# A two-layer transformer trunk: six of twelve modulation units move from a TensorE product to a VectorE sum

### What does this kernel compute?

```python
sc, scc = silu(c), silu(c_ctx)                 # one for latents, one for context
for l in range(2):
    mod_x = sc  @ w_mod[l] + b_mod[l]          # w_mod[l]: 1024 x 6144
    mod_c = scc @ w_mod[l] + b_mod[l]
    sh1, sc1, g1, sh2, sc2, g2 = split(mod, 6) # for x and for ctx
    h = x * (1 + sc1) + sh1
    y = mixer(h)       # layer 0: windowed + neighbourhood attention; layer 1: differential attention
    x = layernorm(alpha * x + g1 * y)
    h = x * (1 + sc2) + sh2
    x = layernorm(alpha * x + g2 * ffn(h))     # layer 0: SwiGLU; layer 1: top-2-of-8 expert SwiGLU
```

### Which lines change?

Units 2, 3, 8, 9, 10 and 11 (`SUMMED`) no longer go through `mod_chunk`. VectorE multiplies each chunk's two 1024-wide slices by the conditioning value of the partition and adds them into an accumulator (`mod_products`), for units 2 and 3 once for each of the two conditioning vectors; TensorE then adds the 128 partitions of the accumulator with a column of ones (`mod_reduce`). Units 2 and 3 are summed during layer 0's input projection, 8 and 9 during FFN down, 10 and 11 during layer 1's input projection. Units 4 to 7 stay on `mod_chunk`, one chunk in a group of the attention where there were two. The loads follow. In the head modulation chunk 3 is loaded before weight chunk 0, the first two weight chunks are split in halves, and `w_in_ab` is stored so that each of its chunks is contiguous for every partition.

```diff
-MOD_PRE, MOD_ATT, MOD_DOWN = 2, 7, 2
-MOD_LAST = MOD_PRE + MOD_ATT + MOD_DOWN
+MOD_PRE, MOD_ATT0, MOD_ATT = 2, 4, 4
+SUMMED = (2, 3, 8, 9, 10, 11)
...
+        def summed_at(part, step):
+
+            steps = {"in": {i: [4 * 2 + i - 1] for i in range(1, 9)},
+                     "down": {1: [32], 2: [33], 3: [34, 35], 4: [36, 37], 5: [38, 39]},
+                     "in1": {3: [40], 4: [41], 5: [42], 6: [43], 7: [44], 8: [45], 9: [46, 47]}}
+            return steps[part].get(step, [])
...
-        for part in (("mod", 0), ("mod", 1), ("mod", 2), ("weight", 0), ("mod", 3), ("weight", 1),
+        for part in (("mod", 0), ("mod", 1), ("mod", 2), ("mod", 3), ("weight", 0), ("weight", 1),
                      ("mod", 4), ("mod", 5), ("mod", 6), ("mod", 7)):
...
+            def mod_reduce(u):
+
+                bank, at = mod_place(u)
+                pe.wait_ge(s_modsum, SUMMED.index(u) + 1)
+                pe.wait_ge(s_modrow, u)
+                for lane in mod_lanes(u):
+                    one = CN[:, C_ONE + lane * LANE:C_ONE + (lane + 1) * LANE]
+                    for j in range(4):
+                        last = mm(PS[j * LANE:(j + 1) * LANE, bank, at:at + 256], one,
+                                  mod_sum(u, lane)[:, j * 256:(j + 1) * 256],
+                                  start=lane == 0, stop=lane == len(mod_lanes(u)) - 1)
+                last.then_inc(s_modred, 1)
...
                 for i in range(2):
                     scores(i, *gs[i], (0, 1))
-                    mod_chunk(MQ * MOD_PRE + 1 + i)
+                    mod_chunk(MQ * MOD_ATT0 + i)
                     scores(i, *gs[i], (2, 3))
...
-                    if 1 <= i < 2 * MOD_ATT - 1:
-                        mod_chunk(MQ * MOD_PRE + 2 * i + 2)
+                    if i == 0:
+                        mod_chunk(MQ * MOD_ATT0 + 2)
                     turn(i, b, g, 0)
                     turn(i, b, g, 1)
-                    if i < 2 * MOD_ATT - 1:
-                        mod_chunk(MQ * MOD_PRE + 2 * i + 3)
+                    if i < MQ * MOD_ATT - 3:
+                        mod_chunk(MQ * MOD_ATT0 + i + 3)
...
-                    if 1 <= i <= 2 * MOD_DOWN:
+                    if i == 3:
                         pe.wait_ge(s_gate, 8)
-                        for n in range(2):
-                            mod_chunk(MQ * (MOD_PRE + MOD_ATT) + 2 * (i - 1) + n)
-                    if i in (DU + 2, DU + 3):
+                        mod_reduce(8)
+                    if i == 4:
+                        mod_columns(8)
+                    if i == DU + 2:
                         pe.wait_ge(s_yread, y_read[1] + 3)
-                        for n in range(2):
-                            mod_chunk(MQ * MOD_LAST + 2 * (i - DU - 2) + n)
...
+            def mod_products(part, step):
+
+                for m in summed_at(part, step):
+                    u, q = divmod(m, MQ)
+                    w = raw("mod", m).rearrange("p (k n) -> p k n", k=2)
+                    if q == 0:
+                        dve.wait_ge(s_silu, 2)
+                        if u < MOD_ATT0:
+                            dve.wait_ge(s_modred, SUMMED.index(u))
+                        elif u < 10:
+                            dve.wait_ge(s_prod, NPROD)
+                    dve.wait_ge(*landed("mod", m))
+                    for k in range(2):
+                        for lane in mod_lanes(u):
+                            acc, s = mod_sum(u, lane), ST[:, 2 * q + k, lane:lane + 1]
+                            if (q, k) == (0, 0):
+                                last = v.tensor_scalar(acc, w[:, k, :], s, None, ALU.mult)
+                            else:
+                                last = v.scalar_tensor_tensor(acc, w[:, k, :], s, acc, ALU.mult, ALU.add)
+                            if (k, lane) != (1, mod_lanes(u)[-1]):
+                                link(last)
+                    last.then_inc(s_modused, 1)
...
-            split(1)
             mod_columns(0)
             dve.wait_ge(s_modc, 1)
             dve.wait_ge(s_xt, 4)
-            first_split(0)
-            split(2)
+            first_split(0, (0,))
+            first_lo(0, 0, s_hihalf, s_lohalf)
+            first_split(0, (1, 2, 3))
+            first_lo(1, 0, s_hihalf, s_lohalf)
+            first_lo(0, 1, s_hi, s_lo)
+            first_lo(1, 1, s_hi, s_lo)
```

More of the change, by code:

```diff
@@ L67 @@
 C_ID, C_MA, C_MB, C_COS, C_SIN, C_IOTA = 0, 128, 640, 704, 960, 1216
-C_ALL = 1224
+C_ONE, LANES_ONE = 1224, 64
+C_ALL = C_ONE + LANES_ONE
 NS = 3
@@ L107, in shape_constants @@
     cn[:, C_IOTA:C_IOTA + 8] = np.arange(8, dtype=np.float32)
+    for lane in range(2):
+        cn[:, C_ONE + lane * LANE + lane] = 1.0
     return cn
@@ L186, in trunk @@
         SX = sb("SX", [P, 4, 512], F32, 80 * K)
+        SW = sb("SW", [P, 4, 512], F32, 96 * K)
+        MSUM0 = sb("MSUM0", [P, 2, D], F32, R0 + 66 * K)
+        MSUM1 = sb("MSUM1", [P, 2, D], F32, 32 * K)
+        MSUM2 = sb("MSUM2", [P, 2, D], F32, R0 + 60 * K)
+        ROWS0 = sb("ROWS0", [P, 2, 2, P], F32, R0 + 80 * K)
+        ROWS1 = sb("ROWS1", [P, 2, P], F32, R0 + 56 * K)
         PT = sb("PT", [P, 2, 512], F32, R0 + 74 * K)
@@ L358, in mod_row @@
                 return ROWS_PRE[:, u, 0:256].rearrange("p (h q) -> p h q", h=2)
+            if u < MOD_ATT0:
+                return ROWS0[:, u % 2, :, :]
+            if u >= 10:
+                return ROWS1[:, :, :]
             return ROWS_AT[:, 4 + u % 2 * 2:6 + u % 2 * 2, TOK - P:TOK]
@@ L372, in column_place, with mod_sum, mod_lanes @@
                 return 2 + u, 0
-            if u < MOD_PRE + MOD_ATT:
-                return 6, 0
-            return (2 + u % 2, 0) if u < MOD_LAST else (6, 0)
+            return {8: 2}.get(u, 6), 0
+        def mod_sum(u, lane):
+            if u < MOD_ATT0:
+                return MSUM0[:, lane, :]
+            return (MSUM1 if u < 10 else MSUM2)[:, u % 2, :]
+        def mod_lanes(u):
+            return range(2 if u < MOD_ATT0 else 1)
+        def summed_at(part, step):
[3 more added lines that the diff above has]
+            return steps[part].get(step, [])
         chunks = []
@@ L386, in move_chunk @@
             chunks.append(("m", w[kh * 512:(kh + 1) * 512, n0:n0 + 512].rearrange("(k p) n -> p k n", p=P)))
[L388 to L392, removed]
+        for c in range(9):
+            k = 8 if c < 7 else 4
+            chunks.append(("s" if c < 7 else "m", w_in_ab[c].rearrange("p (k n) -> p k n", k=k)))
         C_OUT0 = len(chunks)
@@ L425, in trunk @@
             loads.append(("weight", c))
-            chunks_here = {C_OUT0: MQ * MOD_ATT, C_DN + DU + 4: 2, C_DN + DU + 5: 2}
-            for _ in range(chunks_here.get(c, 2 * (C_DN + 2 < c <= C_DN + 2 + 2 * MOD_DOWN))):
+            mods_here = len(summed_at("in", c - 1)) if 2 <= c <= C_OUT0 else 0
+            mods_here += MQ * MOD_ATT * (c == C_OUT0)
+            mods_here += len(summed_at("down", c - C_DN - 2)) if C_DN < c < C_IN1 else 0
+            mods_here += len(summed_at("in1", c - C_IN1 - 1)) if C_IN1 < c < C_OUT1 else 0
+            for _ in range(mods_here):
                 loads.append(("mod", m_next))
@@ L465, in trunk @@
         s_lo = sem("weights_lo_ready")
+        s_hihalf = sem("first_weights_half_hi_ready")
+        s_lohalf = sem("first_weights_half_lo_ready")
         s_khalf = sem("first_contraction_half_used")
@@ L470, in trunk @@
         s_silu = sem("silu_c_ready")
+        s_modsum = sem("mod_products_summed")
+        s_modred = sem("mod_sums_in_psum")
         s_modrow = sem("mod_row_copied")
@@ L594, in trunk @@
         NG0 = len(groups[0])
-        assert 2 * MOD_ATT <= NG0 - 2 and MOD_LAST + 1 == MOD_UNITS
+        assert MQ * MOD_ATT - 3 <= NG0 - 3 and MOD_PRE + MOD_ATT + len(SUMMED) == MOD_UNITS
         g_base = [0, NG0]
@@ L1055, in mod_chunk @@
                 bank, at = mod_place(u)
-                if q == 0 and MOD_PRE < u < MOD_PRE + MOD_ATT:
+                if q == 0 and u >= MOD_ATT0:
                     pe.wait_ge(s_modrow, u)
@@ L1091, in _ @@
             mod_columns(0)
-            pe.wait_ge(s_lo, 1)
+            pe.wait_ge(s_lohalf, 1)
             first_half(0, 0, 0, range(0, 2))
@@ L1102, in _ @@
             mod_chunk(MQ + 3)
-            pe.wait_ge(s_lo, 2)
+            pe.wait_ge(s_lohalf, 2)
             first_half(2, 1, 0, range(0, 4))
@@ L1156, in turn_latents @@
                     pe.wait_ge(s_yread, y_read[1] + 4)
-                    pe.wait_ge(s_modrow, MOD_UNITS)
-                    pe.wait_ge(s_modc, MOD_UNITS)
+                    pe.wait_ge(s_modrow, 10)
+                    pe.wait_ge(s_modc, 10)
                 pe.wait_ge(s_xh, ln_before[1] + n + 1)
@@ L1272, in project @@
                         turn_context(c - C_IN1 - 1)
+                    if c == 4:
+                        mod_reduce(2)
+                    if c == 6:
+                        mod_columns(2)
+                    if c == C_IN1 + 7:
+                        mod_reduce(10)
```

(107 more changed lines are left out.)

23 lines of the change are left out of this document (10 added, 13 removed).

### What does the profiler show before the change?

The page is one execution under the profiler, slowest core; times in us unless marked ns, Lnnn a source line. Parts: engine busy times, 40 slices in busy tenths (PEclk is TensorE's granted clock), DMA queues, the critical chain, the costliest instruction groups (busy, mean ns, idle before and its releaser), DMA issues.

```text
span 1725.3 us, 28197 instructions
## 1 busy us (share of the span) xinstructions
PE 1622.2 (94%) x11484; PEld 1206.2 (70%) x11484; DVE 876.3 (51%) x1294; ACT 652.3 (38%) x956; POOL 28.7 (2%) x49
## 2 busy tenths in 40 slices
PE   5999999999999999999999999999989999998897
PEld 3886568899999777886766667765556666665464
DVE  2434664899997355844763333334434222223456
ACT  2325662644444333424733333333332223223241
POOL 1200000000000000000000000000000000000000
PEclk8999999999999999999999999999999999999999
DMA  9926843133344545423389999999999999999997
GB/s 351 206 93 237 315 178 107 41 99 99 99 130 151 211 145 172 141 99 101 128 323 415 421 414 408 399 399 421 418 421 421 420 421 421 419 419 415 416 392 289
DMA packets 117440, 481.91 MB, mean 279 GB/s; under 512 B 8218, under 2 KB 52424, under 8 KB 68928
## 3 DMA queue, kind: packets, MB, share of 16 engines
q1 hardware_dynamic: 114720, 472.60, 69.9%
q0 software_dynamic: 2592, 7.51, 2.0%
HBM read 477.20 MB, written 2.87 MB: 278 GB/s over the span
## 4 chain that ended last, share of the span: by engine, by line
PE 64%; DMA 15%; DVE 9%; ACT 5%; issue 4%; SPq 1%; DVEq 0%; ACTq 0%
PE PS L1030 16%; PE PS L1032 15%; PE PS L1031 15%; DMA RAWB<-in_w_exp_up 9%; PE PS L1680 4%; DMA RAWB<-in_w_exp_down 3%; ACT BH L2349 3%; PE PS L1062 3%; DMA RAWA<-in_w_exp_down 2%; PE PS L1752 2%; PE PS L1307 1%; DVE RAWBL L3284 1%; PE PS L1317 1%; PE PS L1329 1%; DMA RAW<-in_w_mod 1%
## 5 line engine op out<-in xcount | busy, mean ns | idle before, releaser
L3284 DVE TENSOR_TENSOR RAWBL<-RAWB,BH 128x2048 fp32r<-128x2048 f32 x44 | 100.9, 2292 | 268.4 <-ACT BH L2349 268.4
L1030 PE MATMUL PS<-HH,WH 128*128 128x256 f32 (+1 forms) x600 | 191.5, 319 | 8.4 <-DVE HL L2580 2.9
L1030 PE MATMUL PS<-BH,HE 128*128 128x512 f32 x448 | 181.1, 404 | 13.6 <-DVE RAWBL L3284 13.5
L3284 DVE TENSOR_TENSOR RAWAL<-RAWA,BH 128x2048 fp32r<-128x2048 f32 x40 | 91.7, 2292 | 193.6 <-ACT BH L2349 193.0
L1031 PE MATMUL PS<-HL,WH 128*128 128x256 f32 (+1 forms) x600 | 190.0, 317 | 0.0
L1032 PE MATMUL PS<-HH,WL 128*128 128x256 f32 (+1 forms) x600 | 190.0, 317 | 0.0
L2541 DVE TENSOR_TENSOR WL<-RAW,WH 128x2048 fp32r<-128x2048 f32 (+1 forms) x41 | 91.8, 2239 | 170.3 <-ACT WH L1949 170.0
L1032 PE MATMUL PS<-BH,LE 128*128 128x512 f32 x448 | 175.6, 392 | 0.0
L2349 ACT ACTIVATE BH<-RAWB 128x2048 fp32r<-128x2048 f32 x44 | 84.2, 1914 | 233.2 <-DMA RAWB<-in_w_exp_up 141.3
L2349 ACT ACTIVATE BH<-RAWA 128x2048 fp32r<-128x2048 f32 x40 | 76.6, 1914 | 207.3 <-DMA RAWA<-in_w_exp_up 131.4
L1949 ACT ACTIVATE WH<-RAW 128x2048 fp32r<-128x2048 f32 (+1 forms) x41 | 76.8, 1874 | 137.9 <-PE PS L1032 137.8
(11 more groups left out here) (402 smaller groups left out, 3126.9 us busy)
## 6 DMA issues: line engine op xcount, KB each, us to landing
RAWB<-in_w_exp_up SPq DMA_DIRECT2D x106, 1024.0 KB, 10.7
RAWA<-in_w_exp_up SPq DMA_DIRECT2D x106, 1024.0 KB, 10.9
RAWA<-in_w_exp_down SPq DMA_DIRECT2D x56, 1024.0 KB, 9.8
RAWB<-in_w_exp_down SPq DMA_DIRECT2D x56, 1024.0 KB, 9.8
RAW<-in_w_mod SPq DMA_DIRECT2D x48, 1024.0 KB, 7.0
RAW<-in_w_ffn_up SPq DMA_DIRECT2D x22, 1024.0 KB, 5.5
RAW<-in_w_in_c SPq DMA_DIRECT2D x12, 1024.0 KB, 5.2
RAW<-in_w_ffn_down SPq DMA_DIRECT2D x10, 1024.0 KB, 7.7
```

Of the source, the lines that this page charges most:

```text
L1030: mm(ps, ah, bh, start=start, stop=False)
L3284: v.tensor_tensor(expert_low(big_place(a, i, end), i), expert_raw(big_place(a, i, end), i), BH[:, a % 2, :].bitcast(F32), ALU.subtract).th ...
```

### What were the times without the change?

| | |
|---|---|
| time, median of 3 | 1726.96 us (1726.7 to 1729.38) |
| profiled execution, its own time | 1727.4 us |
| its span | 1725.3 us |
| TensorE busy | 1622.2 us (94%) |
| VectorE busy | 876.3 us (51%) |
| ScalarE busy | 652.3 us (38%) |
| chain that ended last | PE 64%, DMA 15%, DVE 9%, ACT 5%, issue 4% |

### What was expected?

TensorE was taken to bound every stage touched: 23.2 us of chunks off its path, 4.0 us of reductions added, net 19; 1727 - 19 + 4 (friction) - 1 (head) = 1711 us, predicted 1710.5, range 1704 to 1719.

### What happened to the run time?

The edit cost 1.5% of the run time.

The changed kernel takes 1754.18 us (1753.34 to 1755.35) against 1727.74 us of the kernel before, measured together: a ratio of 1.0146, interval 1.0133 to 1.0159. It is slower by 26 us; 16 us less had been predicted. Its profiled execution has a span of 1752.3 us.

A forecast was written before the change was run, and what follows sets the result against it.

The forecast's parts named there:

- a gain of about 10: FFN down: 12 modulation chunks, two taking 1.86 us, save 11.2 us of TensorE's path; added single-lane reductions cost 0.5 us each.
- all fit, with some friction: VectorE's added passes, 39 us in the input projection, 20 in FFN down, 20 in layer 1's projection, fit those stages.
- a VectorE that falls behind: Both input projections: in-order VectorE delivers lo halves late at some twenty steps, eating the 19 us: 1732 us; slower, chance 0.03.
- 12 chunks of 1.00 us: Layer 0's attention: 12 modulation chunks removed from TensorE save 12.0 us, all of it on the path.
- 2 us for two reductions: Two added TensorE reductions of two-lane units cost 1.0 us each, as many matmuls as a chunk.
- 2 us for the softmax: Attention: with half of TensorE's filler gone, it waits more for the softmax on ScalarE and VectorE; 2 us allowed.
- VectorE's 38 us more: Layer 0's input projection: VectorE gets 39 us more, 31.6 + 39 = 71 of 91 us, which fits.
- The head was to gain 1 us: Head: modulation is ready earlier, but its second half still waits for chunk 7; 1 us gained, no more.
- 2 us of friction: Start of layer 1's input projection: 2 us allowed because VectorE is on the path there.
- 1 us of reductions: Layer 1's input projection: added TensorE reductions of a single lane cost 0.5 us each.

### Why was the prediction wrong?

**The main cause.** The change lost 26.3 us in FFN down (155.5 us where it had been 129.2), where it had been given a gain of about 10. TensorE waits there four times for modulation work, 12.0, 12.4 and twice for 6.6 us together, 31.0 us in all, and runs its first matmuls behind three of these waits at half its clock. These waits come from the order of the work on VectorE and ScalarE. With the sums, the row copies and unit 8's column copy of this stage moved ahead of the weights' split of the same step, and no work added or removed (the reordered kernel), the waits shrink from 31.0 to 3.0 us, the stage takes 119.9 us instead of 155.5 and the kernel 1719.7 us, a ratio to the kernel before of 0.9941 (0.9924 to 0.9957). With the two units of that stage put back on TensorE, and the rest of the change left in, the kernel takes 1724.7 us. The second shows that the loss was in this stage, the first that it was in the order.

**The step that failed.** The prediction compared sums by stage: VectorE busy for 52.5 of 120 us, 20 us more, "all fit, with some friction". The sum was right (VectorE is busy for 78.4 us of this stage's 155.5, where it was 59.9), but it says whether the work can be done in the stage and nothing of when. VectorE takes its work in order. The last two chunks of modulation unit 8 stood behind a split of weights that cannot start before TensorE has ended the fourth step of the FFN's down product, because the split weights have two buffers; and TensorE asked for the sum at the end of that same step. So its wait could not be shorter than what VectorE and ScalarE do from there: 1.9 us for ScalarE's copy, 2.3 + 2.3 for the two lo halves and 5.2 for the four passes of the sum, 11.7 us in all, and 12.0 were measured. The order of these pieces could have been read from the diff and the buffers. The prediction did name a VectorE that falls behind as the way to a slower kernel, but put it in the input projections, where it did not happen, and as a shortage of time, which it was not: idle time stood right before the late split. The Trainium skill, "Perfetto Trace Analysis", section "Tensor Engine Instruction (MATMUL, LD_WEIGHTS)", says that ScalarE, VectorE and GpSimd are strict first in, first out; the trace agrees, with VectorE idle for 3.86 us ahead of a split while ready chunks stood behind it.

**The clock.** No term stood for it. The stage differs by 35.6 us between the changed and the reordered kernel. The waits differ by 31.0 - 3.0 = 28.0 us of them; the 7.6 us that remain are matmuls at 1.2 instead of 2.4 GHz (TensorE is busy for 123.4 and 115.7 us of the stage with the same 528 matmul records; granted clock 0.90 and 1.00). With matmuls of constants in the first wait the granted clock stayed at 1.00 instead of 0.50, and the stretch from this reduction to the next was 2.5 us shorter, though the stage as a whole only 1.3.

**What was right in FFN down.** Chunks taken off TensorE's path do pay there what they cost: 12 chunks gone and two short reductions added were put at 10.2 us, and in the reordered kernel the stage is 129.2 - 119.9 = 9.3 us shorter.

**The attention.** 12 chunks of 1.00 us were said to be all on the path, less 2 us for two reductions and 2 us for the softmax. The stretch from the second half of the first projection to the last value matmuls of the attention, which has both early reductions in it, became 3.4 us shorter (209.0 to 205.7) instead of 8. This term was mis-sized because TensorE was 96% busy and was taken for the only limit. Behind it lies a loop of almost the same length, through ScalarE's exponentials and copies, TensorE's transposes and scores and VectorE's maxima. When nearly half of the filler is gone (28 chunks to 16), TensorE waits for ScalarE's copies in 15 places, 9.2 us in all, where it was 4 and 2.6. Leaving out half of the matmuls of each chunk that remained, 8 us in all, shortened the attention by 0.7 us and lengthened these waits to 14.8. Moving two score tiles ahead of two transposes, which shortens the loop, took the attention of the reordered kernel from 111.8 to 104.6 us (the kernel takes 1710.4 us, ratio 0.9885, 0.9867 to 0.9903) and that of the kernel before, whose filler had hidden the loop, only from 116.7 to 116.3 (ratio 0.9988, 0.998 to 0.9997). That 1710.4 us is the time once predicted is chance: this edit was no part of the change.

**The smaller terms.** The input projection took VectorE's 38 us more without any wait of TensorE, as was said. The head was to gain 1 us and lost 0.6: its first product started 3.7 us earlier, but the second half started at 53.70 instead of 53.09 us. Even that is less than the changed head varies by from one execution to another (52.3 to 54.1 us). With the old head put back the time did not move by more than its noise. Layer 1's projection was to lose 2 us of friction and 1 us of reductions, and lost 1.9, but not by friction: TensorE waits there 4.2 us before and after, and what came is two reductions (1.3 us) and two pairs of column transposes (0.8 us). The 1.9 us behind it are no more than that part of the kernel varies by between executions.

### What carries over to other kernels?

When work moves to an engine with time to spare, write down for each piece what stands ahead of it in that engine's queue and what that waits for, and compare it with the moment at which the consumer asks: busy shares by stage cannot show this. Work that waits for nothing belongs ahead of work that waits for the consumer. And when filler is taken from an engine that is 96% busy, look for the loop that it was hiding: here 12 us of matmuls off TensorE made the attention 4.9 us shorter, and 12.1 us once two steps of the loop were swapped.

### What was not expected of the hardware?

An idle stretch of 12 us on TensorE costs more than its length: behind it matmuls of 512 columns start every 0.43 us instead of 0.23 for up to 6 us; with the clock kept up across one such wait the work behind it took 2.5 us less. A pass of `scalar_tensor_tensor` over 128x1024 in float32 takes 1285 ns, `tensor_tensor` 1221 and `tensor_scalar` with a value by partition 749, so the first pass of a sum, which only multiplies, costs little more than half of the others.
